# The first block of a two-layer decoder trunk: order of its loads, place of its adaptive rows and of its transposes

**Profiler page.** The page is one execution under the profiler, slowest core; times in us unless marked ns, Lnnn a source line. Parts: engine busy times, 40 slices in busy tenths (PEclk is TensorE's granted clock), DMA queues, the critical chain, the costliest instruction groups (busy, mean ns, idle before and its releaser), DMA issues.

```text
span 2816.3 us, 37855 instructions
## 1 busy us (share of the span) xinstructions
PE 2734.2 (97%) x13312; PEld 2206.5 (78%) x13312; DVE 1564.1 (56%) x2636; ACT 1105.6 (39%) x2024; POOL 273.0 (10%) x360
## 2 busy tenths in 40 slices
PE   4999999999999999999999999999999999999999
PEld 4888888676777888888888888877677778888887
DVE  6655446657755656633266653565677365553323
ACT  2322234666554433222242222346655453332222
POOL 1111000111110000110011110001111000011100
PEclk9999999999999999999999999999999999999999
DMA  5645422112222325533335544221112223153332
GB/s 235 238 175 199 142 99 75 61 46 68 76 70 88 97 68 194 194 97 97 98 120 209 194 152 154 86 74 60 53 66 71 90 68 113 46 194 97 97 97 67
DMA packets 86254, 318.55 MB, mean 113 GB/s; under 512 B 9697, under 2 KB 10081, under 8 KB 84706
## 3 DMA queue, kind: packets, MB, share of 16 engines
q1 hardware_dynamic: 86114, 316.76, 33.4%
HBM read 314.62 MB, written 2.10 MB: 112 GB/s over the span
## 4 chain that ended last, share of the span: by engine, by line
PE 87%; DVE 6%; ACT 2%; DMA 2%; DVEq 2%; issue 1%; SPq 0%; POOL 0%; ACTq 0%; POOLq 0%
PE bank L460 20%; PE bank L462 20%; PE bank L461 20%; PE bank L468 6%; PE bank L469 6%; PE bank L467 6%; PE bank L1692 2%; PE bank L1673 2%; PE bank L1656 1%; PE bank L1664 1%; DVE w_low L444 1%; DMA ada_raw<-ada 1%; ACT w_high L438 1%; DVEq L975 1%; DMA ada_start<-ada 1%
## 5 line engine op out<-in xcount | busy, mean ns | idle before, releaser
L460 PE MATMUL bank<-h_high,w_high 128*128 128x512 f32 (+1 forms) x2528 | 980.1, 388 | 20.4 <-DVE h_low L1276 12.2
L462 PE MATMUL bank<-h_high,w_low 128*128 128x512 f32 (+1 forms) x2528 | 959.2, 379 | 0.0
L461 PE MATMUL bank<-h_low,w_high 128*128 128x512 f32 (+1 forms) x2528 | 957.7, 379 | 0.0
L444 DVE TENSOR_TENSOR w_low<-w_raw,w_high 128x1024 fp32r<-128x1024 f32 x437 | 566.0, 1296 | 607.7 <-ACT w_high L438 605.6
L438 ACT ACTIVATE w_high<-w_raw 128x1024 fp32r<-128x1024 f32 x437 | 458.5, 1051 | 356.9 <-PE bank L469 331.6
L460 PEld LDWEIGHTS bank<-h_high,w_high 128*128 128x128 f32 x2528 | 479.8, 190 | 118.0 <-issue 35.2
L462 PEld LDWEIGHTS bank<-h_high,w_low 128*128 128x128 f32 x2528 | 478.8, 189 | 90.6
L461 PEld LDWEIGHTS bank<-h_low,w_high 128*128 128x128 f32 x2528 | 479.6, 190 | 84.2 <-issue 2.4
L467 PE MATMUL bank<-w_high,ffn_high 128*128 128x512 f32 x704 | 275.6, 391 | 0.0
L469 PE MATMUL bank<-w_low,ffn_high 128*128 128x512 f32 x704 | 273.9, 389 | 0.0
L468 PE MATMUL bank<-w_high,ffn_low 128*128 128x512 f32 x704 | 273.9, 389 | 0.0
(11 more groups left out here) (194 smaller groups left out, 2702.8 us busy)
## 6 DMA issues: line engine op xcount, KB each, us to landing
w_raw<-stream SPq DMA_DIRECT2D x440, 512.0 KB, 3.6
ada_raw<-ada SPq DMA_DIRECT2D x128, 512.0 KB, 3.6
ada_start<-ada SPq DMA_DIRECT2D x8, 1024.0 KB, 17.0
mixer_consts<-mixc SPq DMA_DIRECT2D x2, 1152.0 KB, 5.2
x<-x_in SPq DMA_DIRECT2D x1, 2048.0 KB, 18.6
silu_c<-silu_row SPq DMA_DIRECT2D x4, 512.0 KB, 4.2
out<-x SPq DMA_DIRECT2D x8, 256.0 KB, 2.1
lru_w<-lruw SPq DMA_DIRECT2D x2, 512.0 KB, 3.8
```

The costliest lines, as they stand in the source:

```text
L444: eng.tensor_tensor(wL[:, slot], raw[:, slot], wH[:, slot].bitcast(F32), ALU.subtract).then_inc(lo_ready[slot].sem, 1)
L460: eng.matmul(o, a, rhs_h, start=first, stop=False)
L461: eng.matmul(o, a, rhs_l, start=False, stop=False)
L462: return eng.matmul(o, b, rhs_h, start=False, stop=last)
```

**Timings so far.**

| What | Value |
| --- | --- |
| Time, median of 3 runs | 2816.88 us (2814.65 to 2821.28) |
| Time of the profiled execution | 2818.1 us |
| Its span | 2816.3 us |
| TensorE busy, of the span | 2734.2 us (97%) |
| VectorE busy | 1564.1 us (56%) |
| ScalarE busy | 1105.6 us (39%) |
| Granted TensorE clock, 0 to 140 us | 1.00 in every stretch of 10 us |
| TensorE busy in 0 to 30 us, 30 to 40 us, 40 to 50 us | 0.00 us, 4.14 us, 9.06 us |
| Moved by DMA in 10 to 20 us and 20 to 30 us | 424 and 422 GB/s |
| Moved by DMA in 30 to 40 us and 40 to 50 us | 231 and 2 GB/s |

**Task.**

```python
def rmsnorm(x, g):
    y = x * lax.rsqrt(jnp.mean(x * x, axis=-1, keepdims=True) + EPS)
    return y * g

mod = (jax.nn.silu(c) @ w_ada[l] + b_ada[l]).reshape(B, 9, 1, D_MODEL)

def sandwich(x, y_fn, g_pre, g_post, shift, scale, gate, resid_w):
    h = rmsnorm(x, g_pre) * (1.0 + scale) + shift
    return x + resid_w * gate * rmsnorm(y_fn(h), g_post)

def swiglu(h, w_in, w_out):                # D_FF = 2816
    gate, up = jnp.split(h @ w_in, 2, axis=-1)
    return (jax.nn.silu(gate) * up) @ w_out

x = sandwich(x, lambda h: swiglu(h, ffn1_w_in[l], ffn1_w_out[l]), g[0], g[1], mod[:, 0], mod[:, 1], mod[:, 2], 0.5)
```

**Change tried.** x is loaded before the adaptive rows, in four blocks, each with its own semaphore, and the adaptive rows follow in eight loads of one shift row and one scale row each; the three weight units go behind the first of these, and two small loads of constants go last. The inverse norms are applied to x before it is transposed (two blocks on ScalarE, two on VectorE), so that TensorE transposes x with the identity, one tile of 512 tokens at a time, and no diagonal matrices are formed. Four of the eight scale rows are laid out for TensorE, which multiplies them with a column form of silu(c) in eight small products each; VectorE reduces the other four and all shift rows. A tile of h is made once its own two rows are there: ScalarE applies scale and shift and takes the high part, VectorE the low part, and the products of that tile follow for all 512 tokens. TensorE also runs 8 and then 3 products whose result is not used. The later openings are as before.

```diff
--- before.py
+++ after.py
@@ -164,7 +164,8 @@
 ADA_OUT = ADA_FFN[0]
 
 
-ADA_GROUPS = 8
+ADA_GROUPS = KD
+PE_ROWS = 4
 
 ADA_ROWS = [[[], [0], [1], [2]], [[3], [4], [5, 6], [7]]]
 
@@ -223,6 +224,7 @@
         ada_start = at("ada_start", [P, 2 * KD, D], F32, M0)
         c_row = at("c_row", [P, D], F32, M0 + 64 * K)
         silu_start = at("silu_start", [P, D], F32, M0 + 68 * K)
+        x_start = at("x_start", [P, TB, D], F32, M0 + 72 * K)
         silu_dram = nc.dram_tensor("silu_row", (1, D), F32, kind="Internal").ap()
 
         sq = at("squares", [P, 2, T], F32, Z0)
@@ -329,7 +331,19 @@
         lo_ready = [sig(f"lo_ready{i}", per_slot, 1) for i in range(RING)]
         unit_done = [sig(f"unit_done{i}", per_slot, 1) for i in range(RING)]
         consts_in = sig("consts_in", 0)
-        x_loaded = sig("x_loaded", 0)
+        x_loaded = [sig(f"x_loaded{i}", 0) for i in range(TB)]
...
@@ -489,19 +503,19 @@
         def _(sp):
             sp.dma_start(c_row[:, :], cvec.partition_broadcast(P)).then_inc(consts_in.sem, 16)
             sp.dma_start(parv[:, 0:3 * KD], par0).then_inc(consts_in.sem, 16)
+            sp.dma_start(skt[:, 0:KD], ccol).then_inc(consts_in.sem, 16)
             sp.dma_start(ident[:, :], consts[:, 0:P]).then_inc(consts_in.sem, 16)
-            sp.dma_start(ones[:, :], consts[:, P:2 * P]).then_inc(consts_in.sem, 16)
-            sp.dma_start(all_par[:, :, :], pars).then_inc(consts_in.sem, 16)
-
-            rows = 2 * KD // ADA_GROUPS
-            for g in range(ADA_GROUPS):
-                sp.dma_start(ada_start[:, rows * g:rows * (g + 1)], ada0[:, rows * g:rows * (g + 1)]
-                             ).then_inc(ada_start_in[g].sem, 16)
-                if g == ADA_GROUPS // 2 - 1:
+            for tb in range(TB):
+                sp.dma_start(x[:, tb], x_in[:, tb]).then_inc(x_loaded[tb].sem, 16)
+
+            for g in range(KD):
+                sp.dma_start(ada_start[:, 2 * g:2 * g + 2], ada0[:, 2 * g:2 * g + 2]).then_inc(ada_start_in[g].sem, 16)
+                if g == 0:
                     for u in range(LEAD):
                         sp.dma_start(raw[:, u], stream[u]).then_inc(raw_full[u].sem, 16)
-                    sp.dma_start(x[:, :, :], x_in).then_inc(x_loaded.sem, 16)
             sp.dma_start(raw[:, LEAD], stream[LEAD]).then_inc(raw_full[LEAD].sem, 16)
+            sp.dma_start(ones[:, :], consts[:, P:2 * P]).then_inc(late_in.sem, 16)
+            sp.dma_start(all_par[:, :, :], pars).then_inc(late_in.sem, 16)
 
             def load_unit(l, u, i=0):
                 ll, slot, n = use_of(l, u)
@@ -605,9 +619,8 @@
                 pool.tensor_tensor(recip[:, g % 8:g % 8 + 1], rsum[:, c:c + 1], mone, ALU.pow
                                    ).then_inc(recip_ready.sem, 1)
 
-            pool.wait_ge(consts_in.sem, 16 * 5)
-            for tb in range(TB):
-                rstd_diag(0, -1, tb)
+            pool.wait_ge(start_ms.sem, 1)
+            pool.tensor_tensor(rsx, msx, mhalf[:, 0:TB], ALU.pow).then_inc(start_rs.sem, 1)
             for l in range(DEPTH):
                 for f in range(2):
                     def turn(i):
@@ -879,20 +892,37 @@
                 c = SLOT_OF[[3, 6, 0][which]]
                 return lambda j: mod[:, c * KD + j:c * KD + j + 1]
 
-            s.wait_ge(consts_in.sem, 16 * 5)
+            s.wait_ge(consts_in.sem, 16 * 4)
+            s.activation(skt[:, KD:2 * KD], skt[:, 0:KD], ACT.Tanh, scale=0.5).then_inc(c_tanh.sem, 1)
             s.activation(silu_start[:, :], c_row[:, :], ACT.Tanh, scale=0.5).then_inc(c_tanh.sem, 1)
-            for u in range(LEAD):
-                s.wait_ge(raw_full[u].sem, 16)
-                s.wait_ge(unit_done[u].sem, 1)
-                s.activation(wH[:, u], raw[:, u], ACT.Copy).then_inc(hi_ready[u].sem, 1)
-
-            s.wait_ge(x_loaded.sem, 16)
-            for i in range(2 * TB):
-                if i % 2 == 0:
+
+            for tb in range(TB):
+                s.wait_ge(x_loaded[tb].sem, 16)
+                if tb:
                     s.drain()
-                squares_x(i // 2, i % 2)
+                s.activation(junk[:, :, :].rearrange("p a n -> p (a n)"), x[:, tb], ACT.Square,
+                             accum_out=sx[:, tb:tb + 1]).then_inc(start_sq.sem, 1)
+            s.wait_ge(start_rs.sem, 1)
+            for tb in range(2):
+                s.activation(x_start[:, tb], x[:, tb], ACT.Copy, scale=rsx[:, tb:tb + 1]).then_inc(start_xn[0].sem, 1)
+            split_high(s, 0, 0)
+            for j in range(KD):
+                s.wait_ge(start_tr.sem, j + 1)
+                s.wait_ge(start_vec.sem, j + 1)
+                if j >= 2:
+
+                    s.wait_ge(start_h.sem, j - 1)
+                s.activation(tu[:, j % 2], bank[4 + j % 4][:, :], ACT.Identity, scale=vecA[:, j:j + 1],
+                             bias=mod[:, 7 * KD + j:7 * KD + j + 1]).then_inc(start_hu.sem, 1)
+                s.wait_ge(start_hu.sem, j + 1)
+                s.activation(hH[:, j], tu[:, j % 2], ACT.Copy).then_inc(start_hh.sem, 1)
+                if j == 0:
+                    for u in range(1, LEAD):
+                        split_high(s, 0, u)
+            split_high(s, 0, LEAD)
             for l in range(DEPTH):
-                opening(l, -1, U_FFN[0])
+                if l > 0:
+                    opening(l, -1, U_FFN[0])
                 for f in range(2):
                     u0 = U_FFN[f]
 
@@ -1307,30 +1337,69 @@
             v.sem_inc(ffn_lo.sem, 2)
             v.sem_inc(u_evicted.sem, 2)
             v.sem_inc(v_evicted.sem, 2)
+            b1 = mod_sum
+            v.wait_ge(consts_in.sem, 16 * 4)
+            v.tensor_scalar(b1[:, :], parv[:, KD:2 * KD], 1.0, None, ALU.add)
             v.wait_ge(c_tanh.sem, 1)
-            v.wait_ge(consts_in.sem, 16 * 5)
+            v.scalar_tensor_tensor(skt[:, KD:2 * KD], skt[:, KD:2 * KD], 1.0, skt[:, 0:KD], ALU.add, ALU.mult)
+            v.drain()
+            v.tensor_scalar(recip[:, :], skt[:, KD:2 * KD], 0.5, None, ALU.mult).then_inc(silu_col_ready.sem, 1)
+            v.wait_ge(c_tanh.sem, 2)
             v.scalar_tensor_tensor(silu_start[:, :], silu_start[:, :], 1.0, c_row[:, :], ALU.add, ALU.mult)
             v.drain()
             v.tensor_scalar(silu_start[:, :], silu_start[:, :], 0.5, None, ALU.mult).then_inc(silu_ready.sem, 1)
             v.drain()
-            for g in range(2 * KD):
-                if g == KD:
-                    for u in range(LEAD):
-                        v.wait_ge(hi_ready[u].sem, 1)
-                        v.tensor_tensor(wL[:, u], raw[:, u], wH[:, u].bitcast(F32), ALU.subtract
-                                        ).then_inc(lo_ready[u].sem, 1)
-                if g == 2 * KD - 4:
-                    for tb in range(TB):
-                        mean_x(0, -1, tb)
-                v.wait_ge(ada_start_in[g * ADA_GROUPS // 16].sem, 16)
-                v.tensor_tensor_reduce(ada_start[:, g], ada_start[:, g], silu_start[:, :], 1.0, parv[:, g:g + 1],
-                                       ALU.mult, ALU.add, mod[:, 7 * KD + g:7 * KD + g + 1])
-            v.drain()
-            v.scalar_tensor_tensor(vecA[:, :], mod[:, 8 * KD:9 * KD], 1.0, parv[:, 2 * KD:3 * KD], ALU.add, ALU.mult)
+            v.wait_ge(start_sq.sem, TB)
+            v.tensor_scalar(msx, sx[:, 0:TB], 1.0 / D, EPS, ALU.mult, ALU.add).then_inc(start_ms.sem, 1)
+            v.wait_ge(start_rs.sem, 1)
+            for tb in range(2, TB):
+                v.tensor_scalar(x_start[:, tb], x[:, tb], rsx[:, tb:tb + 1], None, ALU.mult
+                                ).then_inc(start_xn[1].sem, 1)
+
+            def start_low(j):
+
+                v.wait_ge(start_hh.sem, j + 1)
+                v.tensor_tensor(hL[:, j], tu[:, j % 2], hH[:, j].bitcast(F32), ALU.subtract).then_inc(start_h.sem, 1)
+            for j in range(KD):
+                v.wait_ge(ada_start_in[j].sem, 16)
+                v.tensor_tensor_reduce(ada_start[:, 2 * j], ada_start[:, 2 * j], silu_start[:, :], 1.0, parv[:, j:j + 1],
+                                       ALU.mult, ALU.add, mod[:, 7 * KD + j:7 * KD + j + 1])
+                if j < PE_ROWS:
+                    v.drain()
+                    v.wait_ge(start_scale.sem, j + 1)
+                    v.scalar_tensor_tensor(vecA[:, j:j + 1], bank[3][:, j:j + 1], b1[:, j:j + 1],
+                                           parv[:, 2 * KD + j:2 * KD + j + 1], ALU.add, ALU.mult
+                                           ).then_inc(start_vec.sem, 1)
+                else:
+                    v.tensor_tensor_reduce(ada_start[:, 2 * j + 1], ada_start[:, 2 * j + 1], silu_start[:, :], 1.0,
+                                           b1[:, j:j + 1], ALU.mult, ALU.add, mod[:, 8 * KD + j:8 * KD + j + 1])
+                    v.drain()
+                    v.tensor_tensor(vecA[:, j:j + 1], mod[:, 8 * KD + j:8 * KD + j + 1],
+                                    parv[:, 2 * KD + j:2 * KD + j + 1], ALU.mult).then_inc(start_vec.sem, 1)
```

(99 more changed lines are left out.)

**Forecast.** TensorE was taken to bound the kernel nearly everywhere, so its first block's start matters; 24 + 7 + 14.5 plus 2.2 us put the release at about 47.7 us, 12 us earlier, giving 2805 us, between 2799 and 2810.

**Effect.** About level: a run takes 0.28% less time than it did.

| | Before | After |
| --- | --- | --- |
| Time, median (11 runs each) | 2817.99 us (2814.65 to 2822.81) | 2811.34 us (2806.92 to 2814.21) |
| Ratio, with 95% interval | | 0.9972 (0.9964 to 0.998) |
| Span of the profiled execution | 2816.3 us | 2812.4 us |

A forecast was written before the change was run, and what follows sets the result against it.

The forecast's parts named there:

- 12 us forecast: First block's release: at about 47.7 us instead of 59.8 us, 12 us earlier, giving a kernel time of 2805 us.
- VectorE sets the pace and TensorE's work fits beneath it: First block after its first products: VectorE's work per tile sets the time; TensorE's 72 products of 512 columns fit beneath.
- 24 us to the first products: Start of kernel: x first, less data before the weights' end, three splits of 1.22 us; first products at 24 us.
- 7 us for tiles 1 to 3: First block: one reduction and a low part on VectorE, about 2.4 us a tile, as TensorE takes the scale row.
- 14.5 us for tiles 4 to 7: First block: two reductions, a low part and small operations on VectorE, about 3.6 us a tile.
- 2.2 us for the tail: End of the first block: the last low part plus a weight split, 2.2 us, before the release.
- the rival that it is the clock alone: First block, two-row run: VectorE's waits are a symptom of TensorE's halved clock; 2810 us; no chance given.
- the release decides: End of first block: the last low part's end releases the next block's loads, so the change is judged by it, 59.8 us before.
- the wait behind the block stays: Behind the first block: TensorE's stall remains, because the next block's load starts from the same release.
- the first weight split, put at 16.5 us: Start of kernel: with 5.1 MB instead of 6.3 MB ahead, the split starts at about 16.5 us instead of 19.29 us.
- 3.6 us for each of the late tiles: First block, tiles 4 to 7: two reductions, a low part and small operations on VectorE, about 3.6 us each.
- The counter-case: First block: every tile in series, about 4.7 us, eight ending near 62 us; kernel 2819 us; no separate chance given.

The follow-up runs named there:

- the early release: Kernel after, with the first block's two small h buffers placed elsewhere, so that the tile for silu(c) is free at once; 2805.27 us, ratio 0.995 to the kernel before.

**Why 6.65 us came of the 12 us forecast.**

**What made the kernel faster.** Before, all 16 adaptive rows were summed before the first tile of h; now a tile of h is made once its own two rows have landed, so the first products start at 23.63 us instead of 42.83 us. Most of those 19 us are used up again, since VectorE now makes its reductions between the tiles, 3.2 to 3.7 us for a tile with two of them. What counts is the first block's release, the moment at which VectorE is done with it and frees the tile that the next block's loads wait for. It moved from 59.75 to 52.96 us, 6.8 us earlier, and the kernel takes 6.65 us less (2811.34 us against 2817.99). That these two agree so closely is partly luck, as the release is that of one execution, whose span is only 3.9 us shorter. But time follows release over the variants too: with two scale rows on TensorE, with all four widened to 128 columns, as the change was made, and without its filling products (those whose result is not used), VectorE copied the next parameters, its last step before the release, at 46.10, 49.45, 52.71 and 56.36 us, and the kernel took 2805.2, 2808.82, 2811.34 and 2815.38 us: 10.3 us of release, 10.2 us of time.

**The step that failed: VectorE sets the pace and TensorE's work fits beneath it.** The release was forecast as 24 us to the first products, 7 us for tiles 1 to 3, 14.5 us for tiles 4 to 7 (counted from 0) and 2.2 us for the tail, 47.7 us. Measured from the second tile's reduction: 23.03 us, then 12.95 us to the reduction of tile 4 at 35.98 us, 13.5 us for tiles 4 to 7 (to 49.48 us), and 3.5 us. Start and tiles 4 to 7 each came out 1 us better than forecast, the tail 1.3 us worse, and tiles 1 to 3 took 5.95 us more. The forecast counted moving scale rows to TensorE as a saving of VectorE's time; the rows' own time on TensorE, 1.84 us each at the full clock, and VectorE's wait for them stood in it at nothing. VectorE needs each row's result before it can finish the tile, and in TensorE's queue scale rows 2 and 3 stand behind the nine products of an earlier tile. Those of tile 1 in turn wait for a low part that VectorE makes only after its wait for row 2, so around tile 3 the two engines took turns. VectorE waited 1.84 and 5.57 us, 7.4 us in all, to save reductions of 1.2 us each.

**What that wait is made of.** With the scale rows widened to 128 columns and nothing else changed, the clock stayed at 1.00 from 20 to 60 us and the waits were 1.97 and 3.04 us: 5.0 us is the order of the queue with the rows' own time, and 2.4 us of the 7.4 is the clock at half. So the rival that it is the clock alone falls: most of the waiting stays at the full clock. With only two scale rows on TensorE, both ahead of the first products, there was no such wait, the parameters were copied at 46.10 us instead of 52.71 us, and the kernel took 2805.2 us, 6.1 us less than the change as it was made. So the main cause of the shortfall of 5.4 us is the two later scale rows on TensorE, above all their place in its queue.

**What was overlooked: TensorE's clock.** The forecast worked with TensorE at full speed because the granted clock read 1.00 before. After the change it reads 0.50, the lower level of 1.2 GHz, from 29.4 to 39.6 us, and TensorE's products of 512 columns come every 0.43 us instead of every 0.23 us. From 21.9 us up to the fall TensorE had done two scale rows of one-column products, one tile's products and four transposes, and after a pause of 0.41 us the first products of the next tile. The clock falls again at about 63.6 us, within a wait of 5.2 us, and the products behind that wait run at the lower level until 70.3 us. Half of these 5.8 us, an estimated 2.9 us, comes off the gain: TensorE went on 7.16 us earlier behind that wait (64.53 us against 71.69 us), but from about 100 us on the same FFN step (`ffn_high` on ScalarE) starts only 4.4 us earlier (101.03 us against 105.47 us), and the profiled span is 3.9 us shorter. The other runs go with this: the four fastest of the eleven (2806.92 to 2808.85 us) have a mean granted clock of 0.995, the three slowest (2813.48 to 2814.21 us) 0.993. The Trainium skill, in "TensorE: Matmul & The Clock Gate", section "What's actually happening", says that the throttled state is the default and that activity releases it; the trace agrees, since without the filling products TensorE's first products came every 0.43 us, and with them every 0.23 us.

**What was right.** That the release decides was right: it had been forecast that the wait behind the block stays, since its load starts from there. TensorE went on 11.9 us after the release before and 11.6 us after it now, and as its own work had run out sooner, the wait grew from 2.3 to 5.2 us. With the tile in question, the one for silu(c), free from the start, and so without the release, the wait and the slow stretch behind it were gone and the kernel took 2805.27 us, although the first block itself ended only 2.4 us earlier. The forecast's first products (24 us against 23.63 us) stood, in part by luck: the first weight split, put at 16.5 us, started at 17.40 us, as ScalarE was normalising x until then, and the steps behind it took less than estimated. Its 3.6 us for each of the late tiles stood as well (3.2 to 3.7 us from reduction to reduction). The counter-case, each tile going round all engines in series at 4.7 us, was exceeded for one tile alone: from the reduction of tile 3 to that of tile 4 it took 7.6 us (28.39 to 35.98 us).

**What stays open.** Why the clock fell at 29.4 us rather than earlier or later isn't shown. It did not fall there with wide scale rows or with two of them; with the early release, and the same products in the same order, it fell twice, for 3.4 us each (from 28.0 and from 34.8 us), so its length varies. Two scale rows on TensorE together with the early release weren't tried, nor was another order on VectorE, with a tile's low part ahead of the wait for the next row. Nor does a run take apart the other parts of the change, the order of the loads and the place of the transposes.

**What to carry to other kernels.**

When a small piece of work is moved to an engine with a long queue to relieve another, ask when its result is needed and what stands ahead of it in that queue: here the last two of four one-column rows saved VectorE 1.2 us each and cost it 7.4 us of waiting. What ends earlier is worth only what the next dependent load makes of it, so follow the release, not the first product. Read the granted clock again after a change that gives TensorE pauses or thin products, and count half of a slow stretch as lost where TensorE sets the pace, here about 2.9 of 5.8 us.

**What the runs showed of the hardware that was not expected.**

- A pass with one moving column costs TensorE nearly as much as one with 128: 16 passes took 1.84 us with one column and 1.95 us with 128. With four rows of the first the granted clock fell to 0.50 in the first block; with four of the second, or two of the first, it did not.
- The granted clock of a window can read 1.00 where the spacing of the products is that of the lower level. In the kernel after, the filling products' passes start every 0.85 us until about 9 us and every 0.43 us from then on, and both windows read 1.00; without them, the first tiles' products of 512 columns came every 0.43 us at 25 us, the spacing that they have in the kernel after where its clock reads 0.50, in a window that reads 1.00. The spacing of like products has to be read beside the clock.
